# Masking half of PT on GpSimd in a fused attention and convolution layer

## What was changed

In the steps of the prompts, GpSimd multiplies the first 1024 columns of PT (kb = 0, the neighbour key block) by their mask, at the plan's S1 event of the same step and after the first exponential; VectorE multiplies only the other 1024 (kb = 1), where it did all 2048 before. The samples' steps stay as they were. The product with V waits for both semaphores.

```diff
+        s_msp = sem("masked_prev")
...
                     e.wait_ge(s_msk, i + 1)
+                    if i >= 2:
+                        e.wait_ge(s_msp, i - 1)
                     if i >= 1:
                         e.wait_ge(s_on, i)
...
-                    mk = masks[:, 1:3, :][:, ::-1, :] if u == 0 else masks[:, 0:2, :]
-                    v = p[:].rearrange("p k g (a t) -> p k (g a) t", t=128)
-                    ins = e.tensor_tensor(out=v, in0=v, in1=mk.unsqueeze(2).broadcast_to([128, 2, 8, 128]), op=ALU.mult)
+                    v = p[:, 1, :, :].rearrange("p g (a t) -> p (g a) t", t=128)
+                    ins = e.tensor_tensor(out=v, in0=v, in1=masks[:, 1:2, :].broadcast_to([128, 8, 128]), op=ALU.mult)
...
+            def mask_prev(i):
+                u, _ = STEPS[i]
+                v = PT[i % 2][:, 0, :, :].rearrange("p g (a t) -> p (g a) t", t=128)
+                mk = masks[:, 2:3, :] if u == 0 else masks[:, 0:1, :]
+                e.wait_ge(s_exp, 2 * i + 1)
+                e.tensor_tensor(out=v, in0=v, in1=mk.broadcast_to([128, 8, 128]), op=ALU.mult).then_inc(s_msp, 1)
...
             for ev in plan:
+                if ev[0] == "S1" and 2 <= ev[1] < NS:
+                    if ev[1] == 2:
+                        e.wait_ge(d_mask, 32)
+                    mask_prev(ev[1])
                 if ev[0] == "W":
                     load_w(ev[1])
```

More of the change, by code:

```diff
@@ L489, in build_program @@
         s_cpo, s_cso, s_half = sem("conv_p_out"), sem("conv_s_out"), sem("half_taps")
-        s_es, s_sc, s_exp, s_msk, s_pv = sem("esink_done"), sem("scores"), sem("exp"), sem("masked"), sem("pv")
+        s_es, s_sc, s_exp, s_msk, s_msp, s_pv = sem("esink_done"), sem("scores"), sem("exp"), sem("masked"), sem("masked_prev"), sem("pv")
         s_den, s_ri, s_on, s_gate = sem("den"), sem("den_inv"), sem("o_normed"), sem("o_gated")
```

## The computation

```python
diff = pb[:, :, None] - kpos[:, None, :]
mask = (diff >= 0) & (diff <= WINDOW) & (kpos[:, None, :] >= 0)
s = jnp.einsum('bnqkgd,bnskd->bnkgqs', qb, kk).astype(jnp.float32) * (HEAD_DIM ** -0.5)
s = jnp.where(mask[None, :, None, None], s, NEG_INF)
p = _sink_softmax(s, sinks).astype(v.dtype)
o = jnp.einsum('bnkgqs,bnskd->bnqkgd', p, vv)
```

## Where the time went without the edit

| | before |
|---|---|
| median of 3 runs | 773.48 us (772.97 to 773.69) |
| profiled execution, own time | 774.57 us |
| its span on the slowest core (core 2) | 773.3 us |
| spans of the 8 cores | 768.9 to 773.3 us |
| PE busy | 742.6 us (96%) |
| DVE busy | 485.4 us (63%) |
| ACT busy | 376.2 us (49%) |
| POOL busy | 94.5 us (12%), 184 instructions |
| granted clock (1 = full) | 0.999 to 1.0 on all cores |
| PE busy, 400 to 440 / 440 to 480 / 480 to 520 / 520 to 560 us | 39.72 / 39.54 / 40.00 / 40.00 us |
| DVE busy, 400 to 420 / 420 to 440 / 440 to 460 / 500 to 520 us | 17.04 / 12.13 / 14.61 / 13.82 us |

### One profiled run, no edit

The page is one execution under the profiler, slowest core; times in us unless marked ns, Lnnn a source line. Parts: engine busy times, 40 slices in busy tenths (PEclk is TensorE's granted clock), DMA queues, the critical chain, the costliest instruction groups (busy, mean ns, idle before and its releaser), DMA issues.

```text
span 773.3 us, 15919 instructions; the slowest of 8 cores (768.9 to 773.3 us)
## 1 busy us (share of the span) xinstructions
PE 742.6 (96%) x5060; PEld 394.1 (51%) x5060; DVE 485.4 (63%) x821; ACT 376.2 (49%) x911; POOL 94.5 (12%) x184
## 2 busy tenths in 40 slices
PE   2999999999999999899999999999999999999998
PEld 1776644454444444365555666665544444444443
DVE  2777687888888978756888676777523323233333
ACT  3676454568988988855654554454111111111000
POOL 1143252100111000100000111112111111100000
PEclk9999999999999999999999999999999999999999
DMA  8967631384849447990332455557733359401984
GB/s 256 318 211 135 82 62 27 52 138 53 109 62 135 66 61 101 136 91 14 52 56 49 77 82 77 76 84 97 109 56 55 55 90 212 80 1 57 321 289 150
DMA packets 72625, 81.83 MB, mean 106 GB/s; under 512 B 47520, under 2 KB 48288, under 8 KB 71904
## 3 DMA queue, kind: packets, MB, share of 16 engines
q0 software_dynamic: 16672, 33.19, 29.6%
q1 hardware_dynamic: 55872, 47.63, 26.7%
HBM read 93.78 MB, written 13.51 MB: 139 GB/s over the span
## 4 chain that ended last, share of the span: by engine, by line
PE 82%; DMA 6%; DVE 4%; ACT 4%; issue 3%; SPq 0%; DVEq 0%; ACTq 0%; POOL 0%; POOLq 0%
PE p_pair L874 28%; PE p_pair L737 19%; PE p_pair L756 10%; PE p_pair L891 8%; PE p_pair L799 7%; PE p_pair L720 3%; DMA s_qT<-s_qb 3%; PE p_pair L780 2%; PE p_pair L839 2%; PE p_pair L829 2%; ACT s_qb L1017 1%; DMA s_wst<-w_b 1%; DMA s_oT<-s_onb 1%; DMA s_nwb<-norm_w 1%; PE p_pair L711 1%
## 5 line engine op out<-in xcount | busy, mean ns | idle before, releaser
L737 PE MATMUL p_pair<-s_xnT,s_ring 128*128 128x512 bf16 (+2 forms) x1152 | 221.8, 343 | 5.6 <-DVE s_gbuf L1131 3.3
L737 PEld LDWEIGHTS p_pair<-s_xnT,s_ring 128*128 128x128 bf16 x1152 | 101.4, 97 | 110.4 <-issue 8.0
L874 PE MATMUL p_pair<-s_xnT,s_ring 128*128 128x512 bf16 x512 | 121.0, 378 | 0.0
L756 PE MATMUL p_pair<-s_wqkv,s_xnT 128*128 128x512 bf16 x416 | 98.0, 379 | 0.0
L1038 ACT ACTIVATE s_PT<-p_pair 128x1024 bf16<-128x1024 f32 x66 | 67.6, 1024 | 54.3 <-PE p_pair L780 51.8
L874 PEld LDWEIGHTS p_pair<-s_xnT,s_ring 128*128 128x128 bf16 x512 | 49.2, 97 | 57.5 <-issue 0.5
L1426 POOL DMA_DIRECT2D s_ring<-w_g x64 | 33.9, 539 | 315.6 <-PE p_pair L839 118.6
L799 PE MATMUL p_pair<-s_xnT,s_wza 128*128 128x256 bf16 (+1 forms) x576 | 70.9, 267 | 0.9 <-DVE s_za L1212 0.8
L1017 ACT ACTIVATE s_qb<-s_qr,s_rq 128x64 bf16<-128x64 f32 x272 | 68.7, 334 | 0.3 <-ACT s_rq L1009 0.3
L756 PEld LDWEIGHTS p_pair<-s_wqkv,s_xnT 128*128 128x128 bf16 x416 | 40.2, 97 | 47.4
L1227 DVE SCALAR_TENSOR_TENSOR s_sgb<-s_sgb,p_pair 128x512 f32<-128x512 f32 x32 | 21.9, 686 | 62.2 <-PE p_pair L874 62.2
(11 more groups left out here) (126 smaller groups left out, 938.0 us busy)
## 6 DMA issues: line engine op xcount, KB each, us to landing
s_ring<-w_g POOLq DMA_DIRECT2D x64, 256.0 KB, 6.3
s_xbuf<-xin SPq DMA_DIRECT2D x18, 512.0 KB, 7.7
s_xo<-xin SPq DMA_DIRECT2D x17, 512.0 KB, 8.8
y<-s_xo SPq DMA_DIRECT2D x34, 256.0 KB, 5.1
s_ring<-w_b POOLq DMA_DIRECT2D x24, 256.0 KB, 6.0
s_wst<-w_b SPq DMA_DIRECT2D x8, 512.0 KB, 7.7
s_wqkv<-w_qkv POOLq DMA_DIRECT2D x6, 512.0 KB, 12.0
s_wza<-w_za POOLq DMA_DIRECT2D x8, 256.0 KB, 6.9
```

The source lines that it names most:

```text
L737: ins = e.matmul(o, lhsT=ring[ch % RING][:, kk, :], rhs=xnT[:, kk, c0:c0 + width], start=(kk == 0), stop=(kk == 7))
L756: ins = e.matmul(bank(Q_BANK[t % 4]), lhsT=xnT[:, k, xcol(u)], rhs=wqkv[w % 2][:, k, :], start=(k == 0), stop=(k == 7))
L874: ins = e.matmul(merge_bank(*ev), lhsT=ring[ch % RING][:, k, :], rhs=(xnT, qT, xnT, obT)[ty][:, k, c0:c0 + 512], start=(k == 0), stop=(k = ...
```

## A guess before measuring

The prediction took TensorE to set the time in the attention steps. About 5 us lost to VectorE standing aside, less 1.9 us of waits returned, made plus 3 us: forecast 776.5 us, range 772.2 to 783.

## Measured

Change in run time: +0.37%.

The changed kernel took 776.72 us (median of 6 runs), the kernel before 773.50 us in the same sessions: a ratio of 1.0037, with a 95% interval from 1.0024 to 1.005. One execution of the changed kernel with a reduced granted clock (818.86 us) is left out of the ratio. The profiled execution took 776.84 us, its span is 775.6 us on core 3, and the granted clock is 1.0 on all cores, as before. PE is busy for 742.6 us in both profiles; DVE rose from 485.4 to 500.6 us although its mask was halved, and POOL from 94.5 to 169.9 us.

What follows compares the result with a forecast made beforehand.

Steps and rivals of the forecast that it cites:

- the price of the holding: Attention steps: VectorE standing aside for GpSimd costs TensorE about 5 us over the eight to ten dense steps.
- a count and a size that both missed: The count is eight to ten dense attention steps; the size is about 0.6 us more lost by TensorE in each.
- TensorE sets the time in the attention steps: From 400 to 560 us TensorE is busy for 39.5 to 40.0 us of every 40 us.
- VectorE's saving: Halving VectorE's mask gives back about 0.6 us in each of 32 steps, nearly all off the path.
- the 1.9 us of waits charged to VectorE: TensorE's idle time from 400 to 560 us: 1.1 us for masks, 0.8 us for z_a; the most the change can return.
- a one-column multiply and a fill of 72 columns: Profile rows of 776 ns and 417 ns; the fill stretched in proportion bounds GpSimd's mask at about 6 us.
- GpSimd by itself ends in time: A step's first exponential ends at 407.94 us, its product with V starts at 416.02 us, so GpSimd's mask fits between.
- the two engines don't run side by side on SBUF inputs: A VectorE operation with both inputs in SBUF stands aside for GpSimd; TensorE loses about 0.6 us more per dense step.
- eight to ten dense steps: The attention steps over which the loss of about 0.6 us each was counted, about 5 us together.
- The 0.6 us: VectorE's half mask, due at 409.52 us, begins at about 410.9 and ends at 411.5; TensorE already waits at 410.99 us.
- the mask being the operation held: The operation standing aside for GpSimd is VectorE's half mask of the step before, which TensorE already waits 0.22 us for.
- The strongest way to the other side: Engines overlap freely and the mask waits vanish, giving 772.0 us; chance of faster by over 0.2% was 0.15.

## Looking back

### Why the prediction was right

The forecast was 776.5 us, and 776.72 us was measured. The mechanism was the one forecast; that the number came so close is in part luck, as the price of the holding was built from a count and a size that both missed. The main cause of the 3.2 us is that GpSimd's multiply (2.32 us in each of 32 steps) holds VectorE's operations with two inputs in SBUF, and that this costs TensorE more than VectorE's shorter mask gives back. With GpSimd's multiply taken away and VectorE's half mask kept, the kernel took 770.79 us, where the kernel before took 773.15 us in the same session.

- That TensorE sets the time in the attention steps was right: its busy time is 742.6 us in both kernels, and the attention steps got longer by its waits for VectorE (1.1 us for masks before, 2.9 us after).
- VectorE's saving was said to be 0.6 us in each step, nearly all off the path, and worth at most the 1.9 us of waits charged to VectorE. The first part holds: 32 x 0.53 us = 17 us (1.215 us before, 0.683 us for a half) moved the end by 2.3 us. The bound of 1.9 us was too low, since halving alone shortened the stretch from the first exponential to the last product with V from 194.9 to 192.6 us (means of eight cores). TensorE's idle time there fell by 1.4 us, and its busy time, for the same matmuls, by another 0.9 us (192.3 to 191.4 us), which no wait accounts for.
- GpSimd's multiply was taken as 2 to 3 us, between bounds from a one-column multiply and a fill of 72 columns. It measured 2.32 us. The Trainium skill, "GPSIMD Engine Reference", section "Elementwise — side-by-side cycle accounting", has 4497 ns for an addition of two fp32 inputs with 2048 columns; half of that, an estimate of 2.25 us, agrees with the trace, which is of a bf16 multiply.
- That GpSimd by itself ends in time was right. No wait of TensorE is charged to it. With GpSimd filling the same columns twice (1.9 us per step, same semaphores) in place of multiplying, the kernel took 769.75 us, below the kernel before.
- That the two engines don't run side by side on SBUF inputs was the step that decided, and no row of before showed it. It holds: the attention's gate, untouched by the change, went from 685 to 1344 ns on average, the half mask up to 2651 ns, and both end about 0.55 us behind GpSimd. Between 340 and 560 us VectorE was busy for 170.7 us in the changed kernel, against 139.7 us with GpSimd's multiply taken away. So about 31 us of holding reached TensorE as 5.1 us (a stretch of 197.7 us against 192.6 us). The Trainium skill, "SBUF — State Buffer", section "Who interferes with whom", says that a VectorE instruction with two SBUF inputs contends with a GpSimd instruction that reads SBUF and not with one that only writes it. The runs agree on both: a half mask fully inside a fill kept its 0.68 us.
- The price was put at about 5 us, from 0.6 us in each of eight to ten dense steps, and less 1.9 us gave plus 3 us. The sum was met (5.1 - 2.3 = 2.8 us in the attention steps), but not by that count, and this is the lucky part. The 0.6 us took the long end of 2 to 3 us for GpSimd (407.94 + 3 = 410.9 us); in the step it was read from, GpSimd took 2.24 us and TensorE waited 0.49 us for the mask in place of 0.22 us, so 0.27 us more. The waits for masks were six, not eight to ten, and rose by 1.8 us in all; a late mask of the samples added 0.6 us and the merge's gate 0.4 us. Of the 5.1 us, 3.8 us is idle time of TensorE and 1.3 us is longer busy time for the same matmuls, which the forecast had no term for. Some of the loss came after 470 us, where VectorE has more room: TensorE lost 0.3 and 0.45 us in the two stretches of 30 us from 474 us on, in which it never idled before.
- That the loss comes from the mask being the operation held is too narrow. With GpSimd's multiply made to wait for VectorE's mask, so that it can't hold it, the kernel took 775.79 us, 1.0042 times the kernel before, where the change had 1.0037. The gate of the attention was held instead (1394 ns on average), and the mask behind it came late.
- The strongest way to the other side, both engines running freely side by side, was priced at 772.0 us. No term gives that number: 773.5 us less all 1.9 us of waits is 771.6 us, less the 1.1 us for masks 772.4 us. That way didn't come about; VectorE's relief without the holding measured 770.8 us.

What VectorE's load does to the price was seen when it masked all 2048 columns and GpSimd multiplied the first half as well: 784.72 us, 11.3 us more in the attention steps than before. The same GpSimd work costs 5.1 us with VectorE's mask halved and 11.3 us with it whole; VectorE is held for longer in the second case (38 us against 31 us) and has less room behind it, and no run separates the two.

### What to carry to other kernels

Before handing GpSimd part of VectorE's elementwise work, list VectorE's operations with two SBUF inputs in that stretch: each may have to wait out the whole GpSimd instruction, and here 2.32 us on GpSimd replaced 0.53 us on VectorE. Shifting the GpSimd instruction behind VectorE's mask only changed which operation was held. Two pairings ran side by side here at full speed: a GpSimd fill, which only writes SBUF, beside VectorE's half mask (0.95 and 0.68 us), and GpSimd's multiply beside VectorE operations with one input in PSUM (0.68 and 0.69 us, as before).

### What was not expected

- Two fills of 1024 bf16 columns (951 ns each) on GpSimd, half a mask on VectorE: 769.75 us, with no stretching at all. GpSimd's work was expensive for VectorE only as a multiply, which reads SBUF.
- Halving a mask that TensorE visibly waited 1.1 us for gave 2.3 us. The waits that a profile charges were not an upper bound on the gain.
- Over eight cores the attention steps spread over 1.7 us before (194.1 to 195.8 us) and over 0.1 us after. The spread goes with one wait of TensorE for the z_a tile near 440 us, from none on three cores to 1.3 us on the one with the longest stretch, behind a VectorE gate that waited for a DMA transpose. It is missing on all cores of the changed kernel and also with GpSimd's fills, which hold nothing on VectorE. So VectorE's holding is not what evens out the cores; why the transposes held it up less in both isn't known.
